# Modulation vectors of four share a PSUM bank and one turn to columns; the mean squares of x are taken in two parts

**Profiler page.** How to read it: one execution, slowest core, us unless ns; L and a number is a source line. 1 busy time by engine, 2 the same in 40 slices (tenths; PEclk the granted TensorE clock), 3 DMA queues, 4 the chain that set the end, 5 groups by cost and what they waited for, 6 DMA issues and landing times. The chain is left out here.

```text
span 2289.5 us, 31310 instructions
## 1 busy us (share of the span) xinstructions
PE 2184.6 (95%) x12478; PEld 1672.9 (73%) x12478; DVE 1230.3 (54%) x2046; ACT 875.4 (38%) x1474; POOL 26.1 (1%) x38
## 2 busy tenths in 40 slices
PE   7999899899999999999999999998999999999998
PEld 6788659665444444588888888756888888888887
DVE  1175134441111111267777774466777777786776
ACT  2112224321111111265464453246554544554554
POOL 1000000010000000000000001000000000000000
PEclk9999899999999999999999999999999999999999
DMA  9997676269999999965554465104465544555351
GB/s 359 396 341 293 259 294 217 99 262 393 428 429 428 429 428 428 396 233 184 165 185 137 158 239 143 50 1 147 148 221 166 171 158 148 205 171 169 122 202 38
DMA packets 205505, 540.29 MB, mean 236 GB/s; under 512 B 7375, under 2 KB 120601, under 8 KB 193097
## 3 DMA queue, kind: packets, MB, share of 16 engines
q1 hardware_dynamic: 202488, 529.59, 61.5%
q0 software_dynamic: 2192, 6.57, 1.1%
q10 hardware_dynamic: 704, 2.47, 0.3%
HBM read 537.55 MB, written 1.05 MB: 235 GB/s over the span
## 5 line engine op out<-in xcount | busy, mean ns | idle before, releaser
L1053 PE MATMUL lo<-xs,wp 128*128 128x512 f32 x3904 | 688.6, 338 | 12.6 <-DVE wp L2161 9.4
L1053 PEld LDWEIGHTS lo<-xs,wp 128*128 128x128 f32 x3904 | 596.1, 188 | 103.7 <-issue 16.6
L806 ACT ACTIVATE wp<-ring 128x1024 fp32r<-128x1024 f32 (+1 forms) x500 | 404.1, 832 | 307.0 <-PE hi L1053 179.3
L2161 DVE TENSOR_TENSOR wp<-ring,wp 128x1024 fp32r<-128x1024 f32 (+1 forms) x500 | 460.0, 940 | 2.9 <-ACT wp L806 2.9
L1053 PE MATMUL hi<-hs,wp 128*128 128x512 f32 x2016 | 369.1, 341 | 3.4 <-DVE hs L2407 3.2
L1053 PE MATMUL lo<-ring,scratch 128*64 128x512 f32 x1536 | 336.0, 593 | 27.9 <-DMA ring<-in_moe_w_up_dram 16.4
L1053 PEld LDWEIGHTS hi<-hs,wp 128*128 128x128 f32 x2016 | 310.5, 189 | 49.6 <-DVE hs L2407 3.6
L1053 PEld LDWEIGHTS lo<-ring,scratch 128*64 128x64 f32 x1536 | 129.2, 137 | 223.7 <-issue 209.8
L1053 PE MATMUL lo<-ht,ring 128*128 128x256 f32 (+1 forms) x640 | 137.1, 374 | 5.3 <-DVE ring L2363 3.0
L1053 PEld LDWEIGHTS lo<-ht,ring 128*128 128x128 f32 x640 | 118.5, 193 | 25.0 <-issue 4.3
L2206 DVE TENSOR_REDUCE scratch<-lo 128x256 f32<-128x512 f32 x110 | 76.0, 691 | 75.6 <-PE lo L1053 75.6
(11 more groups left out here) (416 smaller groups left out, 2270.5 us busy)
## 6 DMA issues: line engine op xcount, KB each, us to landing
ring<-in_mod_w_dram SPq DMA_DIRECT2D x72, 1024.0 KB, 13.3
ring<-in_moe_w_up_dram SPq DMA_DIRECT2D x32, 2048.0 KB, 17.3
ring<-in_moe_w_down_dram SPq DMA_DIRECT2D x32, 2048.0 KB, 13.0
ring<-in_moe_w_gate_dram SPq DMA_DIRECT2D x31, 2048.0 KB, 15.8
ring<-in_ffn_w_gate_dram SPq DMA_DIRECT2D x55, 1024.0 KB, 5.6
ring<-in_ffn_w_up_dram SPq DMA_DIRECT2D x55, 1024.0 KB, 9.0
ring<-in_ffn_w_down_dram SPq DMA_DIRECT2D x50, 1024.0 KB, 9.9
ring<-in_w_in_dram SPq DMA_DIRECT2D x20, 1024.0 KB, 11.5
```

The source lines that it names most:

```text
L806: act.activation(wp[:, q % SLOTS, 0, k:k + w.shape[1], :], w, ACT.Copy).then_inc(piece_hi, 2 // len(parts))
L1053: return pe.matmul(dst, lhsT, rhs, start=start, stop=stop, **kw)
L2161: tt(wp[:, q % SLOTS, 1, k:k + w.shape[1], :], w, wp[:, q % SLOTS, 0, k:k + w.shape[1], :].bitcast(F32), ALU.subtract).then_inc(piece_lo, ...
```

**Old kernel.**

| what | value |
|---|---|
| median of 3 runs | 2289.75 us (2288.93 to 2298.37) |
| profiled execution, its own time | 2291.3 us |
| its span in the profile | 2289.5 us |
| busy: PE, DVE, ACT | 2184.6, 1230.3, 875.4 us |
| share of the chain that ended last: PE | 45% |
| mean granted TensorE clock | 0.989 |

**Task.**

```python
m  = jnp.split((jax.nn.silu(c)[:, None] @ mod_w[i] + mod_b[i])[:, None, :], 9, axis=-1)   # per layer i
mc = jnp.split(jax.nn.silu(c_ctx) @ mod_w[i] + mod_b[i], 9, axis=-1)
...
x_lat = macaron_ffn(x_lat, norm_g[i, 0], m[0], m[1], m[2], ...)
# the end of the first block, whose mean squares the kernel takes by halves of 128 tokens
x = rmsnorm(x, final_norm_g)
```

**Change tried.**

- The bank of vectors 0 to 3 is one, and so are those of 4 to 7 and of 8 to 11. `silu(c)` and `silu(c_ctx)` stand at columns 6 and 7 of a wider tile, and vector q of its group of four takes the 32 columns that begin at 6 - 2q, so that its two rows fall at 2q and 2q+1. The four accumulate in the bank; only the first starts it.
- One copy of the bank, one turn (its constant, the moving operand, has 16 columns instead of 4) and one copy of the columns serve four vectors: three of each in place of twelve for vectors 0 to 11. They are issued with vector 3 (stage 4), vector 7 (level 1) and vector 11. The last turn moves behind the product that forms the mean for the mixer's norm, which no longer waits for it. Vectors 12 to 17 are as before.
- `norm_stats(4, ...)` is split: the first 128 tokens of `x` when the mixture of experts is done, the other 128 inside the first tile of the feed-forward layer, behind ScalarE's copy of the gate's half and its rounding of the next piece.
- In that first tile VectorE does its part of the next weight piece (`rest_next`) before the product of the two halves, not after it.

```diff
@@ -46,6 +46,8 @@
 
 
 MOD_IN, MOD_LEVELS = 7, 12
+BATCH = 4
+TURNS = MOD_LEVELS // BATCH + VECTORS - MOD_LEVELS
 
 
 def u_in(j):
...
@@ -352,12 +354,20 @@
         dn_w = part(0, 2, UNIT)
         dn_sg, dn_h = (side[:, 1, 4 * T * a:4 * T * a + 4 * T].rearrange("p (f t) -> p f t", f=4) for a in range(2))
 
-        mrow = [(part(13440 + P + PLACES, 2 * T), tmp[:])[m % 2] for m in range(VECTORS)]
+        def turn_of(m):
+
+            return m // BATCH if m < MOD_LEVELS else MOD_LEVELS // BATCH + m - MOD_LEVELS
+
+        def first_of(m):
+
+            return m // BATCH * BATCH if m < MOD_LEVELS else m
+
+        mrow = [(part(13440 + P + PLACES, 2 * T), tmp[:])[turn_of(m) % 2 if m < MOD_LEVELS else m % 2] for m in range(VECTORS)]
         mrow[16] = part(12288, 2 * T)
-        mbank = [hi[:, m % 4, :] for m in range(MOD_LEVELS)] + [hi[:, 1, :], lo[:, 2, :], lo[:, 3, :], lo[:, 2, :], lo[:, 2, :], lo[:, 3, :]]
+        mbank = [hi[:, m // BATCH, :] for m in range(MOD_LEVELS)] + [hi[:, 1, :], lo[:, 2, :], lo[:, 3, :], lo[:, 2, :], lo[:, 2, :], lo[:, 3, :]]
         tbank = mbank[0:MOD_LEVELS] + [lo[:, 1, :]] + mbank[MOD_LEVELS + 1:]
-        fold = desc[:, PER_GROUP:PER_GROUP + 4]
-        moe_gain = desc[:, PER_GROUP + 4:PER_GROUP + 4 + KC]
+        fold = desc[:, PER_GROUP:PER_GROUP + 4 * BATCH]
+        moe_gain = desc[:, PER_GROUP + 4 * BATCH:PER_GROUP + 4 * BATCH + KC]
 
         qe, qo, kaT, va = part(0, CC, T), part(1024, CC, T), part(2048, CC, KEYS), part(6144, 4, CW)
         kept, vb = unit_of(U_ATT + 4), as_rows(U_ATT + 5)[:, 0:2, :].rearrange("p a n -> p (a n)").rearrange("p (c n) -> p c n", c=4)
...
@@ -584,12 +594,13 @@
             def col(r, n=1, t=0):
                 return cols[:, t, r:r + n]
 
-            def norm_stats(r, src, turned=0, ready=None, squares=xn):
-
-                link(act.activation(small[:, 82:83], eps[:], ACT.Sqrt))
+            def norm_stats(r, src, turned=0, ready=None, squares=xn, halves=range(TT)):
+
+                if 0 in halves:
+                    link(act.activation(small[:, 82:83], eps[:], ACT.Sqrt))
                 if turned:
                     act.wait_ge(norm_turned, turned)
-                for t in range(TT):
+                for t in halves:
                     if ready:
                         act.wait_ge(ready[0], TT * ready[1] - TT + t + 1)
                     act.activation(squares[:, t, :], src[:, t, :], ACT.Square, accum_out=ss[:, t:t + 1]).then_inc(norm_sq, 1)
...
@@ -619,8 +630,8 @@
             act.wait_ge(x_spare_loaded, 16)
             norm_stats(0, x, 0)
             act.wait_ge(cols_ready, 5)
-            act.activation(silu_c[:, :, 0], col(R_C, KC), ACT.Silu).then_inc(col_math, 1)
-            act.activation(silu_c[:, :, 1], col(R_CCTX, KC), ACT.Silu).then_inc(col_math, 1)
+            act.activation(silu_c[:, :, 2 * BATCH - 2], col(R_C, KC), ACT.Silu).then_inc(col_math, 1)
+            act.activation(silu_c[:, :, 2 * BATCH - 1], col(R_CCTX, KC), ACT.Silu).then_inc(col_math, 1)
             act.activation(lbc[:, 0, :], small[:, 0:CC], ACT.Sigmoid).then_inc(col_math, 1)
 
             norm_out(0, 0, col(R_MIX, KC))
...
@@ -633,8 +644,9 @@
 
             def mod_cols(m):
 
-                act.wait_ge(md_turned, m + 1)
-                act.activation(mod[:, m // NMOD, m % NMOD].rearrange("p v c -> p (v c)"), tbank[m][:, 0:2 * KC], ACT.Copy).then_inc(md_cols, 1)
+                act.wait_ge(md_turned, turn_of(m) + 1)
+                at = 2 * KC * first_of(m)
+                act.activation(mod[:].rearrange("p l m v c -> p (l m v c)")[:, at:2 * KC * (m + 1)], tbank[m][:, 0:2 * KC * (m + 1) - at], ACT.Copy).then_inc(md_cols, 1)
 
             for j in range(10):
                 if j in (1, 2, 3, 5):
...
@@ -649,22 +661,24 @@
                     wait_used(act, u_in(j))
                     dst = (gcT if j < 8 else grT2)[:, 4 * (j % 2):4 * (j % 2) + 4, :]
                     act.activation(dst, lo[:, 2 * (j % 2):2 * (j % 2) + 2, :], ACT.Sigmoid).then_inc(mix_gate, 1)
-                if j < MOD_IN:
+                if j == BATCH - 1:
                     mod_copied(j)
-                if 1 <= j <= MOD_IN:
-                    mod_cols(j - 1)
+                if j == BATCH + 1:
+                    mod_cols(BATCH - 1)
 
             for v in range(1, LEVELS + 4):
                 if v <= LEVELS + 1:
                     act.wait_ge(lev_diff, v)
                     act.activation(eb[v % 2], eb[v % 2], ACT.Exp).then_inc(lev_exp, 1)
-                if v % 2:
-                    mod_copied(MOD_IN + v // 2)
-                else:
-                    mod_cols(MOD_IN + v // 2 - 1)
+                if v == 1:
+                    mod_copied(MOD_IN)
+                elif v == 2:
+                    mod_cols(MOD_IN)
+            mod_copied(MOD_LEVELS - 1)
 
             act.wait_ge(mix_math, 1)
             act.activation(eb[0], acc, ACT.Square).then_inc(rms_sq, 1)
+            mod_cols(MOD_LEVELS - 1)
             act.wait_ge(rms_ms, 1)
             act.activation(eb[1][:, 0, :], hi[:, 1, 0:T], ACT.Sqrt, bias=eps[:], scale=1.0).then_inc(rms_std, 1)
             act.wait_ge(mix_math, 2)
...
@@ -826,6 +840,8 @@
                     act.wait_ge(h_mul, n - 1)
                 act.activation(sg[:, s % 2], lo[:, 2 * (s % 2), T:2 * T], ACT.Copy).then_inc(g_half, 1)
                 round_next(up_q(f, s, 0))
+                if n == 0:
+                    norm_stats(4, x, squares=part(10240, TT, D), halves=(1,))
                 act.wait_ge(g_sum, n + 1)
                 act.activation(sg[:, s % 2], sg[:, s % 2], ACT.Silu).then_inc(g_silu, 1)
                 round_next(up_q(f, s, 1))
...
@@ -885,7 +901,7 @@
                     round_piece(c)
             round_piece(3)
             act.wait_ge(moe_done, 1)
-            norm_stats(4, x, squares=part(10240, TT, D))
+            norm_stats(4, x, squares=part(10240, TT, D), halves=(0,))
 
             def residual_columns(s):
 
...
@@ -1105,16 +1121,17 @@
             before = [None, None, (mix_u, 1), (mix_cg, 1), (mix_q, 1), (mix_f, 1), (mix_v, 1), (mix_g, 1), (mix_gate, 1), (mix_gate, 2)]
             def mod_unit(m, j):
 
-                if m >= 4 and j == 0:
-                    pe.wait_ge(md_cols, m - 3)
+                q = m - first_of(m)
+                if m >= MOD_LEVELS and j == 0:
+                    pe.wait_ge(md_cols, turn_of(m - 4))
                 n = u_mod(m) + j
                 wait_unit(pe, n)
                 for k in range(4):
                     for c in range(2):
                         for h in range(2):
                             g = 2 * h + k % 2
-                            ins = mm(mbank[m][32 * g:32 * g + 32, c * T:c * T + T], silu_c[:, 4 * j + k, :],
-                                     as_rows(n)[:, k, c * 512 + h * T:c * 512 + h * T + T], j == 0 and k < 2 and c == 0, j == 1 and k >= 2,
+                            ins = mm(mbank[m][32 * g:32 * g + 32, c * T:c * T + T], silu_c[:, 4 * j + k, 2 * BATCH - 2 - 2 * q:2 * BATCH + 30 - 2 * q],
+                                     as_rows(n)[:, k, c * 512 + h * T:c * 512 + h * T + T], q + j + c == 0 and k < 2, j == 1 and k >= 2,
                                      tile_position=(0, 32 * g), skip_group_check=True)
                 ins.then_inc(unit_used[n % RING], 1)
 
...
@@ -1123,11 +1140,12 @@
                     mod_unit(m, j)
 
             def mod_turn(m):
-                pe.wait_ge(md_copied, m + 1)
-                turned = tbank[m][:, 0:2 * KC].rearrange("p (v j h b) -> p j b h v", v=2, j=2, h=2)
+                pe.wait_ge(md_copied, turn_of(m) + 1)
+                n = m + 1 - first_of(m)
+                turned = tbank[m][:, 0:2 * KC * n].rearrange("p (q v j h b) -> p j b q h v", q=n, v=2, j=2, h=2)
                 for j in range(2):
                     for b in range(2):
-                        ins = mm(turned[:, j, b], mrow[m][:, j * T + b * P:j * T + b * P + P], fold)
+                        ins = mm(turned[:, j, b], mrow[m][:, j * T + b * P:j * T + b * P + P], fold[:, 0:4 * n])
                 ins.then_inc(md_turned, 1)
 
             pe.wait_ge(col_math, 2)
...
@@ -1144,8 +1162,8 @@
                     mod_product(j)
                 if j == 1:
                     pe.wait_ge(consts_loaded, 16 * 8)
-                if 1 <= j <= MOD_IN:
-                    mod_turn(j - 1)
+                if j == BATCH:
+                    mod_turn(BATCH - 1)
 
 
             def blocks(b):
...
@@ -1170,27 +1188,28 @@
                         ins = mm(blocks(2 * (v % 2))(h, t), z, z)
                 ins.then_inc(lev_s, 1)
                 mod_unit(MOD_IN + (v + 1) // 2, (v + 1) % 2)
-                if v % 2:
-                    mod_turn(MOD_IN + v // 2)
+                if v == 1:
+                    mod_turn(MOD_IN)
             pe.wait_ge(lev_qk, LEVELS + 1)
             pe.wait_ge(lev_kept, LEVELS)
             for h in range(CC):
```

(33 more changed lines are left out.)

**Outcome.** New time over old: 0.9968, so close to no change.

| | kernel before | changed kernel |
|---|---|---|
| median of 15 runs | 2292.04 us (2287.48 to 2303.84) | 2285.89 us (2281.80 to 2292.07) |
| ratio to the kernel before | | 0.9968 (95% interval 0.9956 to 0.9979) |
| profiled execution: time, span | 2291.3, 2289.5 us | 2288.96, 2287.1 us |
| busy PE, DVE, ACT | 2184.6, 1230.3, 875.4 us | 2176.7, 1230.5, 869.4 us |
| mean granted TensorE clock | 0.989 | 0.990 |

The change makes the kernel 7.3 us faster by the ratio (0.0032 x 2292; the interval gives 4.8 to 10.1 us); the two medians differ by 6.2 us. The forecast was 9.7 us faster, 2280.0 us within 2276.0 to 2284.5: the direction is right, and the time lies 1.4 us above the range.

What follows compares the result with a forecast made beforehand. TensorE was taken to set the pace through the mixer's projections, so work leaving it shortens the span. Savings of 5.5 + 1.6 + 2.1 + 0.5 = 9.7 us gave 2280.0 us, range 2276.0 to 2284.5.

Steps and rivals of the forecast that it cites:

- The turns in the projections: Mixer's projections, stages up to vector 6: six turns of 0.92 us leave never-idle TensorE, saving 5.5 us.
- The levels: Levels of the scan: three more turns leave, 2.7 us, of which 1.6 us counts because TensorE then waits for VectorE.
- The mean behind the last vector: End of the levels: the mean's product follows the last vector directly, without copy, turn and copy, saving 2.1 us.
- TensorE's clock behind that mean: At the mean's records: the low clock may fall later with the gap ahead gone, up to 2 us more, outside the sum.
- Nothing gives it back later: After the opening, to the end: the 9.7 us stay saved, as TensorE releases the ring's loads and they shift with it.
- The first feed-forward tile: Feed-forward tile: the 3.68 us wait for a weight piece mostly goes, but TensorE waits at the next; 0.5 us saved.
- The slower rival: Over some 35 us of work, changed gaps keep the clock low for longer, costing 14 us: 2294 us; chance of slower 0.04.

**Why the prediction was wrong in size.**

The kernel became faster because TensorE, which sets the pace of the opening, does nine turns fewer and has one more out of its way, and comes 12.5 us earlier (13.2 in a second trace) to the last scatter, the product that puts the experts' outputs back in place. It became only 7.3 us faster because 5.1 us were lost again behind the expert loop: with 153 instructions fewer ahead of it, the code behind a skipped branch came to lie at the very end of what TensorE had loaded, and it stood still for 4.3 us until the next 16 KB of code came, and then ran at half its clock for some 5 us. How the 5.1 us divide between the stall and the lowered clock, no run separates.

- **The turns in the projections.** Six turns of 0.92 us were to leave, 5.5 us. Six traces bear on it: two with the old order of the turns (the kernel before, and the same with its code shifted by waits) and four with the new one. From the second input projection to the first level of the scan both old ones took 153.47 us, and three of the four new ones 148.11 (149.66 in the fourth, with 3.4 us of half clock at its start): 5.4 us less. Right. Counted from the first projection the traces differ by more (173.3 against 167.4 us on the mean, with 165.7 to 169.7 in the new order), but that holds differences of the first product and of a wait for a load that come before any turn left out. That 16 columns cost no more than 4 was right too (0.92 us a turn).
- **The levels.** Three more turns leave, 2.7 us of work, but VectorE's period of 4.16 us was to limit the gain to 1.6 us. From the first level to the last product the time fell from 36.54 to 34.87 us, by 1.67, and TensorE now waited 0.67 us for VectorE ahead of a level. Right.
- **The mean behind the last vector.** Predicted 2.1 us, by leaving copy, turn and copy out of the way. From the last level product to the mean it was 5.17 us and is 2.98: 2.19 us. Right.
- **TensorE's clock behind that mean.** It was granted at half its speed there before, and the forecast allowed up to 2 us for a later fall, without putting them into the sum. It gave 2.1 to 3.1 us: from the mean to the conv projection 15.21 us in both traces with the old order, whose granted clock averages 0.66 of full speed there, and 12.11 us in three of four with the new order, at a granted clock of 1.00 (13.14 us at 0.87 in the fourth). Before, TensorE had idled twice ahead of the fall, for 0.73 and 0.36 us; those gaps are gone, and the moved turn fills part of the next (2.40 us idle before, 1.60 after). That the gaps are the cause is argued from this, not tested by itself. A term left out of the sum: 0 in it, near 3 measured.
- **"Nothing gives it back later."** The forecast held that what TensorE saves in the opening stays saved to the end, as the ring's loads shift with it. This step failed, and it alone turned a gain larger than forecast into a smaller one. Ring loads did shift with TensorE, as argued: at the last scatter the changed kernel led by 12.5 us, and the load of the ring that was issued at 958.01 us before was issued at 945.65. But from there to the turn of `x`, some pieces into the feed-forward layer, it took 30.91 us in place of 25.84. With 153 waiting instructions put in, so that the code lay where it had lain, the same segment took 25.84 us and the stall was gone. With 103 such instructions put into the kernel before, so that its branch target lay like that of the changed kernel, a stall of 4.2 us appeared and the segment took 29.64 us. The rival, that whoever comes earlier must wait for code or weights, is refuted by both, and by a third kernel: with the 153 instructions and the mean squares whole TensorE came to the scatter 13.7 us earlier than before, and did not stall. The times agree but do not prove it alone: 2279.90 and 2280.51 us for the two kernels with the 153 instructions (ratios 0.9947 and 0.9952), 2285.89 and 2285.20 us for the changed kernel in two sets of executions (0.9968 and 0.9966); the intervals of the two pairs overlap.
- **The first feed-forward tile.** Taking the mean squares in two parts was to be worth 0.5 us: the wait for the fourth weight piece goes, and one for the fifth comes. With the code in its old place the waits moved just so (3.84 us ahead of the fourth, or 3.04 us ahead of the fifth), and the segment took 25.84 us with the squares in two parts and 25.83 in one. That is no clean comparison, as only the first had its scatter at half the clock, which put `x` 0.7 us later behind the start of the scatter; so the half microsecond is neither borne out nor refuted, and the times, 2279.90 and 2280.51 us, do not decide about it. With the stall ahead of it the squares in one piece did better: the stall made the segment 3.8 us longer in the kernel before and 5.1 us in the changed one. An explanation that fits, and was not tested: ScalarE then waited 5.68 us for TensorE's first piece and had half of the squares still to do behind it. From its copy of that piece to its next step on it (the SiLU) it took 4.00 us, and 2.65 in the kernel before with the stall.
- **The slower rival.** A clock low for longer was priced at 14 us "more than is saved", with 2294 us as the time. The two do not agree: 14 us on top of 2280.0 gives 2294, and that is 4.3 us more than the 9.7 saved. It did not come: up to 500 us the clock was granted at one half for 20.5 and 23.9 us in the changed kernel's two traces, and for 30.7 in both with the old order.

The sum as measured: 5.4 + 1.7 + 2.2 + 2.1 to 3.1, less 5.1 (which holds what the squares in two parts are worth), is 6.3 to 7.3 us; the ratio says 7.3 (4.8 to 10.1). So the forecast of the gain came near by two errors that in part cancel, about 3 us too little from the clock and 5.1 us too much behind the loop. That the time fell outside the range has another part: the range was hung on 2289.75 us, the median of three runs, while the kernel before measured 2292.04 in fifteen. 9.7 us below that would be 2282.3 us, inside the range, and the measured 2285.89 us is outside it by 1.4, less than the 2.3 us by which the base moved.

The code load is seen in the trace: a packet of 16,384 bytes on TensorE's instruction queue (q8, whose 83 or 84 packets in a trace all have that size). In all six traces it starts 4.05 to 4.15 us after the start of the last scatter, and the record of the branch begins 0.02 to 0.05 us after that same start; so every one of these kernels fetches there, and what differs is how much code is left until then. In the three that stall TensorE gets through three instructions behind the branch, two weight loads and a matmul, and moves again 1.3 to 1.5 us after the packet's end; in the other three it never waits for it, and 16 to 32 of its records behind the branch begin before the packet has ended. How much code one packet holds can be estimated from the same traces: the median of TensorE's records from one packet to the next is 256 to 258. The two shifts fit that, as 153 instructions taken away and 103 put in, 256 together, stalled TensorE at the same record. So the target of the branch was held (its first three instructions ran), and what was missing was the block after it. The packet of that block came only behind the branch's record, 4.0 to 4.1 us after it; in the 400 us before it TensorE's instruction queue has no packet in any of the six traces.

**What to carry to other kernels.**

Here 153 instructions fewer, or 103 more, ahead of the branch behind the expert loop made the time from the last scatter to the turn of `x` 5.1 and 3.8 us longer with no change in its matmuls, and 153 put back took the 5.1 us away. So in a kernel that has a branch or a loop behind the place of a change, look for what the three traces with the stall showed: idle time ended by "issue" (4.2 to 4.3 us) and a packet on the instruction queue right behind a branch. Test it by padding with waits that are already met, in a place where the engine idles anyway. Pad with care: an instruction with two such waits took 0.107 us here, and with 103 of them at the start of the kernel before TensorE came 2.2 us later to the last scatter. And give a saving upstream a look at the next loop or branch, not only at data and buffers, before calling it carried to the end.

**What the runs showed of the hardware that was not expected.**

- Three traces have TensorE stand still behind a branch whose target it held, as three instructions there ran: 4.2 to 4.3 us idle from one of the filler products behind the branch (they only keep TensorE busy) to the next, and a granted clock of 0.50 for the 6.8 us that begin during the idle time. The same fetch stands in the three traces without the stall, hidden behind the instructions that were still held: 16 to 32 records begin before its packet has ended.
- The feed-forward matmuls of the changed kernel came in two spacings. The mean from start to start (without those over 0.35 us) was 0.174 us between 1600 and 1700 and 0.177 between 2100 and 2200 in one execution, and 0.177 and 0.174 in the next; the records of the lowered clock lie elsewhere. This goes over stretches of a hundred microseconds and more, and from the turn of `x` to the end six executions took 1293.2 to 1302.7 us with the same work there, about as much as single executions of one kernel differ by. What sets it stays open. A difference between two single traces in such stretches says nothing about a change.
